# Attention-gate blocks ordered by token chunk, with a wait per chunk in the merge

## The diff under test

The 16 attention-gate blocks run chunk by chunk: the four weight blocks of chunk 0, then those of chunk 1, and so on, on TensorE and VectorE. The banks, the two `sgm` buffers and ScalarE's order by block number stay. All four gate weights are now used in turn within each chunk. In the third stage TensorE no longer waits at `join_2`; ahead of the branches of each chunk's first unit (0, 8, 16, 24) it waits for that chunk's products only. ScalarE, VectorE and the store queue still wait at `join_2`.

```diff
     def d1_out_count(r):
         w, n = divmod(r, 4)
+        if r >= 40:
+            return s_d1a, r - 15
...
-            if n == 0:
+            if n == 0 and r < 40:
                 pe.wait_ge(*w_cast_count(10 + w))
             if r >= 8:
                 pe.wait_ge(*d1_out_count(r - 8))
-            px(10 + w, n, dbank(r)).then_inc(s_d1mm, 1)
+            if r >= 40:
+                n, c = divmod(r - 40, 4)
+                if n == 0:
+                    pe.wait_ge(*w_cast_count(20 + c))
+                px(20 + c, n, dbank(r)).then_inc(s_d1mm, 1)
+            else:
+                px(10 + w, n, dbank(r)).then_inc(s_d1mm, 1)
...
-        for c in range(4):
-            for n in range(4):
-                dve.wait_ge(s_d1a, 24 + 4 * c + n + 1)
+        for n in range(4):
+            for c in range(4):
+                dve.wait_ge(s_d1a, 24 + 4 * n + c + 1)
                 dve.tensor_tensor(out=attT[:, c, n * 512:(n + 1) * 512], in0=attT[:, c, n * 512:(n + 1) * 512],
-                                  in1=sgm[n % 2][:], op=ALU.mult).then_inc(s_d1d, 1)
+                                  in1=sgm[c % 2][:], op=ALU.mult).then_inc(s_d1d, 1)
...
         gates(0)
         gates(1)
         pe.wait_ge(*r_cast_count(7))
-        join_2(pe)
         for what, m in UNITS:
             if what == "G":
                 if m >= 2:
                     gates(m)
+                if m % 8 == 0:
+                    pe.wait_ge(s_d1d, 38 + 4 * (m // 8) + 4)
                 branches(m)
```

## The program it belongs to

```python
px = _split_proj(hx @ w_in)          # xc, bc, cc, gc, ..., gm, g_conv, g_mla
...
y_conv = (silu(gc) * bc * _short_conv(cc * xc, conv_w)) @ w_out_conv
y_mla = (silu(gm) * att) @ w_out_mla
merged = sigmoid(g_conv) * y_conv + sigmoid(g_mla) * y_mla
y = merged @ w_o
x_new = _layer_norm(DEEPNORM_ALPHA * x + gate_x * y, ln_g, ln_b)
```

## The kernel as it stood

| quantity | value |
|---|---|
| median of 3 runs | 733.27 us (731.5 to 753.9) |
| the profiled execution: its time | 733.44 us |
| the profiled execution: span of the slowest core, core 4 | 732.4 us |
| spans of the eight cores | 727.7 to 732.4 us |
| TensorE matmul busy | 672.3 us (92%) |
| ScalarE busy | 422.9 us (58%) |
| VectorE busy | 343.0 us (47%) |
| GpSimd busy | 149.3 us (20%) |

### One profiled run, no edit

The page is one execution under the profiler, slowest core; times in us unless marked ns, Lnnn a source line. Parts: engine busy times, 40 slices in busy tenths (PEclk is TensorE's granted clock), DMA queues, the critical chain, the costliest instruction groups (busy, mean ns, idle before and its releaser), DMA issues.

```text
span 732.4 us, 17506 instructions; the slowest of 8 cores (727.7 to 732.4 us)
## 1 busy us (share of the span) xinstructions
PE 672.3 (92%) x6747; PEld 301.0 (41%) x6747; DVE 343.0 (47%) x430; ACT 422.9 (58%) x514; POOL 149.3 (20%) x119
## 2 busy tenths in 40 slices
PE   3558879999999999999999999998999999999993
PEld 0123324444444444444443444443444444444441
DVE  0044552444362323243512656587435655655668
ACT  1137489999999999999997224423222222232233
POOL 1025620100000000001000443474002232232232
PEclk9989999999999999999999999999999999999997
DMA  8999931320300100001010577765001212212224
GB/s 239 337 327 286 262 102 51 126 60 11 124 31 2 32 2 4 3 2 59 4 31 2 167 235 219 247 187 162 20 1 58 87 59 87 79 66 87 68 76 172
DMA packets 21297, 76.39 MB, mean 104 GB/s; under 512 B 2401, under 2 KB 4961, under 8 KB 19042
## 3 DMA queue, kind: packets, MB, share of 16 engines
q1 hardware_dynamic: 21218, 75.28, 32.7%
HBM read 64.52 MB, written 8.39 MB: 100 GB/s over the span
## 4 chain that ended last, share of the span: by engine, by line
PE 55%; ACT 23%; DMA 8%; issue 7%; DVE 5%; SPq 1%; POOL 1%; ACTq 0%; DVEq 0%; POOLq 0%
ACT pt L778 23%; PE pb L1201 14%; PE pb L962 11%; PE pb L1210 8%; PE pb L803 6%; PE pb L1234 6%; PE pb L819 5%; DMA xst<-ctx_t 4%; DMA kT<-krot 2%; PE pb L573 2%; DMA xst<-x_t 2%; PE pb L840 2%; DVE attT L1074 1%; DVE st L1271 1%; DVE rr L1267 1%
## 5 line engine op out<-in xcount | busy, mean ns | idle before, releaser
L778 ACT ACTIVATE pt<-pb 128x1024 bf16<-128x1024 f32 x288 | 280.2, 1021 | 8.3 <-PE pb L803 2.0
L803 PE MATMUL pb<-qT,kT 128*32 128x512 bf16 x2304 | 179.2, 380 | 7.4 <-ACT pt L778 5.0
L1201 PE MATMUL pb<-hxT,wgt 128*128 128x512 bf16 x512 | 115.6, 379 | 0.0
L962 PE MATMUL pb<-hxT,wbf 128*128 128x512 bf16 x448 | 96.9, 379 | 0.0
L819 PE MATMUL pb<-pt,vals 128*32 128x512 bf16 x1152 | 90.8, 379 | 0.0
L803 PEld LDWEIGHTS pb<-qT,kT 128*32 128x32 bf16 x2304 | 51.2, 94 | 93.0 <-issue 89.2
L1168 ACT ACTIVATE sgc<-pb 128x512 f32<-128x512 f32 x32 | 19.1, 597 | 101.4 <-PE pb L1201 100.0
L1201 PEld LDWEIGHTS pb<-hxT,wgt 128*128 128x128 bf16 x512 | 50.1, 98 | 60.4
L281 POOL CAST wbf<-wst 128x1024 bf16<-128x1024 f32 x11 | 11.4, 1043 | 270.8 <-PE pb L840 231.2
L962 PEld LDWEIGHTS pb<-hxT,wbf 128*128 128x128 bf16 x448 | 43.8, 98 | 53.1 <-issue 0.4
L840 PE MATMUL pb<-hxT,wbf 128*32 128x512 bf16 x768 | 59.9, 379 | 0.3
(11 more groups left out here) (117 smaller groups left out, 710.0 us busy)
## 6 DMA issues: line engine op xcount, KB each, us to landing
wst<-w_blk SPq DMA_DIRECT2D x40, 512.0 KB, 5.2
wa<-w_ada SPq DMA_DIRECT2D x8, 1024.0 KB, 16.9
xst<-x_t SPq DMA_DIRECT2D x8, 1024.0 KB, 14.0
wst<-x SPq DMA_DIRECT2D x16, 512.0 KB, 3.6
out<-rr SPq DMA_DIRECT2D x15, 512.0 KB, 2.8
wst<-w_ada SPq DMA_DIRECT2D x8, 512.0 KB, 4.6
wst<-w_o SPq DMA_DIRECT2D x8, 512.0 KB, 3.8
kT<-krot SPq DMA_DIRECT2D x8, 256.0 KB, 8.1
```

What stands on the lines that cost most here:

```text
L778: act.activation(out=pt[i % 4][:], in_=Sps[i % 2][:], func=AF.Exp, scale=SM_SCALE).then_inc(s_exp, 1)
L803: ins = pe.matmul(Sps[i % 2][m:m + 32, j * 512:(j + 1) * 512], lhsT=kT[:, h0 + j, kt * 128 + m:kt * 128 + m + 32], rhs=qT[:, qc % 2, h0 + ...
L962: ins = pe.matmul(out, lhsT=wbf[k % 5][:, kc * 128:(kc + 1) * 128], rhs=hxT[:, kc, n * 512:(n + 1) * 512], start=(kc == 0), stop=(kc == 7))
L1201: ins = pe.matmul(gbank(m, t), lhsT=wgt[:, 2 * i + t, kc * 128:(kc + 1) * 128], rhs=hxT[:, kc, n * 512:(n + 1) * 512], start=(kc == 0), st ...
```

## Forecast, written ahead of the run

TensorE was taken as the limit, except while standing still for VectorE. Gains of 3.0 us on core 4 and 1.5 on core 3 leave 729.4 and 729.8, about 2.6 us sooner: 730.6 us, range 728.2 to 733.2.

## On the chip

The kernel needs nearly the same time, 0.23% less.

| | before | after |
|---|---|---|
| median of 19 runs each | 733.27 us | 731.38 us |
| the profiled execution: its time | 733.44 us | 731.57 us |
| span of the slowest core (core 4 in both) | 732.4 us | 730.5 us |
| spans of the eight cores | 727.7 to 732.4 us | 727.5 to 730.5 us |

The ratio of after to before is 0.9977, with a 95% interval of 0.9969 to 0.9985. Of 733.27 us that is 1.7 us less, 1.1 to 2.3 by the interval: small, but clear of noise. One execution of the 19 after took 824.95 us, with cores 0 to 3 at a granted clock of 0.84 to 0.87, and three of the 19 before took 753.9 to 821.64; the ratio leaves these four out.

The account below looks back on a forecast made before the run.

Parts of the forecast that it names:

- TensorE's stop: Merge, core 4: TensorE waits 3.00 us for the last attention-gate product; the 16 branch matmuls run in that gap instead.
- part of the stop comes back: Third gate unit, core 4: TensorE waits for the first sigmoid, leaving some 1.2 us of its wait in a new place.
- the saving of the slowest core: Whole span: core 4 gains 3.0 us, core 3 gains 1.5, so the slowest core ends about 2.6 us sooner.
- The feared loss: Gate blocks: a needed weight landing 15 us later on some core stops TensorE about 5 us; time near 735 us.

## Afterwards

### Why the prediction was right, and where its size was off

**The main cause.** The kernel became 1.7 us faster (ratio 0.9977, interval 0.9969 to 0.9985) because TensorE no longer waits for the last attention-gate product before the first branch products. That wait was 0.66 to 3.00 us on the eight cores of the profiled execution, 1.45 in the mean. The new wait alone, with the old order of blocks, gave 0.9984 (0.9975 to 0.9994); the new order alone, with the old wait, gave 0.9997 (0.9987 to 1.0006). The gain is the wait's. The order is not needed for it: in the old order, too, the first chunk's last product is three products ahead of the end, and no core waited for it.

**Right: TensorE's stop is what bounds the place, and the branches fill it.** The forecast said that the 16 branch matmuls would run straight after the second unit's gates. They do, on every core. What follows moves with them: on core 4 the rest, from the third unit's gates on, takes 223.4 us in both kernels.

**Right: part of the stop comes back at the third unit's gates.** The forecast had TensorE stop there for the first sigmoid, since ScalarE still waits for all products and then loads its table, and put it at 1.2 us on core 4. It was 0.76 us there, with named waits of 0.2 to 0.8 us on four cores and none on the others. The two numbers are of executions in which core 4 came to the first gate unit at different times (494.19 and 496.02 us), so their nearness is in part luck. With ScalarE's wait taken away as well, the stop was gone on all eight.

**Off: the size.** The forecast was 730.6 us, 2.6 us less; measured were 731.38 us and 1.7 us less by the ratio, and the interval's upper end of 2.3 us lies below the forecast. The range, 728.2 to 733.2 us, was so wide that it ended 0.1 us short of the time before; that the time fell within it says little, and the traces and runs have to carry the account. The mis-sized term is the saving of the slowest core, for which the forecast took one profile's two slowest cores, 3.0 us on core 4 and a full 1.5 us on core 3. The 3.00 us were one core in one execution: there GpSimd had waited 3.42 us for a weight block and began to scale the output weights, which slows VectorE's products, 13.0 us ahead of the first gate unit, against 15.3 to 16.8 us on the other seven; so the last product came later against the gates. Of the 40 core traces in which GpSimd does this work at its old place, only two others come near, at 13.7 us. On core 3 the stretch between the second unit's gates and the third's fell from 5.14 to 3.81 us, 1.33 and not 1.5, because 0.36 of stop for the sigmoid came back there. Over all cores the stretch fell by 1.41 us (5.22 to 3.81), inside the measured 1.1 to 2.3. The slowest core changes from one execution to the next (seven different cores in 18 executions of the changed kernel), so the mean over the cores is a better measure than the core that happened to be last.

**Not weighed: why VectorE is late.** The forecast took the lag as given. It comes from GpSimd's scaling of the output weights beside it: a product takes 0.69 us without it and about 2.5 with it (nine in 22.61 us on core 4). When GpSimd was held back until after the last product, the kernel before, with its old wait and old order, reached 0.9978 (0.9968 to 0.9988), the same as the change.

**The feared loss did not come.** The fourth gate weight is needed nine blocks sooner. On core 4 its cast ended at 463.33 us, some 10 us before the block that reads it (an estimate from blocks of 1.73 us), and TensorE waits for it on no core.

Left open: whether the change and the held-back GpSimd together bring more than either was not tried.

### What to carry to other kernels

A barrier between two stages should be looked at consumer by consumer: each needs only the products it reads, and here only the last ones were late. Before the order of work is changed to make a narrower wait possible, count which product the narrower wait needs in the old order; here it was already three products ahead of the end. (The new wait alone gave 0.9984, the new order alone 0.9997.) And ask first why the late engine is late: moving another engine's work by one number gave the same time. For a metric of the slowest of several cores, size a saving by what all cores show, not by the one core that was last in one profile.

### What the runs showed of the hardware

VectorE and GpSimd slow each other when both work on SBUF. VectorE's product of two SBUF operands took 0.69 us alone and about 2.5 us beside GpSimd's multiply of two SBUF operands, about one product to each GpSimd operation, which took 2.70 us in the mean (21.63 for 8) against 2.31 from start to start while VectorE stood still (GpSimd held back, core 1, from 498.80 us). With GpSimd held back into the merge, the merge's multiply, with one operand in PSUM, stayed at 0.69 us beside the same GpSimd work, while the merge's addition of two SBUF operands went up to 2.84 us. The Trainium skill, "SBUF — State Buffer", section "SBUF: two separate sides", says that a VectorE operation with two SBUF inputs and a GpSimd operation that reads SBUF lock each other out, whichever starts first holding the shared ports for its whole instruction. The traces here agree, both in which operations are slowed and in the pace of one to one.

At this place TensorE's granted clock fell in one stop and not in the shorter ones. In the 3.00 us on core 4 of the kernel before it fell about 0.7 us before the stop ended; it was 0.50, the lower level of 1.2 GHz, from 504.25 to 505.91, and 1.00 again from 507.30. The 16 matmuls took 4.78 us where 3.45 is the time at 2.4 GHz: 1.3 us more, nearly half the length of the stop. After 1.85 us of standing still, with the old wait and the new order, the clock stayed at 1.00 and the 16 took 3.45. With one fall on record, no length of stop that brings the clock down follows from this.

A table switch on ScalarE cost 1.42 us from the end of the last SiLU (503.51) to the start of the first sigmoid (504.93), of which 1.28 is the load itself (core 4 of the changed kernel with ScalarE's wait taken away). The Trainium skill, "ScalarE: Activation LUTs", section "What ACT_TABLE_LOAD costs", gives about 1.28 us for the load, which the trace shows, and about 2.66 in all with a drain, which it does not.
